# Router logits computed from un-normed residual rows, with the layer norm brought in afterwards

## What was changed

The rows that are turned and multiplied with the router are now the residual sums before the norm. The router's weights are multiplied by the norm's weight beforehand (on POOL), and per row the logit is made as `rstd * (row @ (g*W)) + (-mean*rstd) * sum(g*W) + sum(b*W) + bias`; the sums over features come from two DVE reductions and a small matmul against ones. The tile's turn stands in the middle of the next tile's output matmuls, its router matmuls behind them. The normed rows are written into the buffer of the tile before, and the next residual rows are loaded two tiles ahead rather than three. POOL applies weight and bias to the last row tile. The low part of the first expert's first weight unit moves from before the last logits to behind the table. The diff is cut: names of semaphores, sizes of constants and the transposing of the small vectors are left out.

```diff
@@ -305,6 +309,17 @@
                         eng.wait_ge(S("sample_conv"), 2 * c + 1)
                         eng.tensor_scalar(tail, tail, pcol(COL_CB + c), None, ALU.add).then_inc(S("sample_conv"), 1)
 
+        routed_w = wrt.rearrange("p (k c) -> p k c", k=KD)
+        shifted_w = mix[:, :, 0:NG + NE]
+
+        def resid(i):
+
+            return trow[(i + 2) % 3][0:rows_of(i)]
+
+        def normed_row(i):
+
+            return trow[(i + 1) % 3][0:rows_of(i)]
+
         def out_bank(i, h):
             return ((3, 7), (0, 1))[i % 2][h]
 
@@ -431,6 +446,9 @@
                 at += n
             sp.dma_start(vec_rows[at:at + 3 * CC, 1, :], conv_c_w[0].rearrange("t (c p) -> (t c) p", p=P)
                          ).then_inc(S("vectors_in"), 16)
+            for c_, src in ((COL_G1, ln1_g), (COL_B1, ln1_b)):
+                sp.dma_start(vec_rows[c_:c_ + KD, 1, :], src[0].rearrange("(c p) -> c p", p=P)
+                             ).then_inc(S("vectors_in"), 16)
             for h in range(2):
                 sp.dma_start(hist_a[0:120, h, :], st_a[0, 4 * h:4 * h + 4].rearrange("b t c -> (b t) c")
                              ).then_inc(S("states_in"), 16)
@@ -493,21 +511,19 @@
             load_t(0)
             sp.wait_ge(S("short_conv"), 2 * CC)
             load_t(1)
-            load_t(2)
             for i in range(NT):
                 sp.wait_ge(S("x1_ready"), i + 1)
                 M = rows_of(i)
-                sp.dma_start(x1_dram[i * P:i * P + M, :], trow[(i + 2) % 3][0:M]).then_inc(S("x1_stored"), 16)
-                sp.dma_start(acc_dram[i * P:i * P + M, :], trow[(i + 2) % 3][0:M]).then_inc(S("sum_stored"), 16)
+                sp.dma_start(x1_dram[i * P:i * P + M, :], normed_row(i)).then_inc(S("x1_stored"), 16)
+                sp.dma_start(acc_dram[i * P:i * P + M, :], normed_row(i)).then_inc(S("sum_stored"), 16)
                 if i == 0:
-                    sp.dma_start(x1_dram[TOK:TOK + P, :], trow[2]).then_inc(S("pad_stored"), 16)
-                    sp.dma_start(acc_dram[TOK:TOK + P, :], trow[2]).then_inc(S("pad_stored"), 16)
+                    sp.dma_start(x1_dram[TOK:TOK + P, :], normed_row(0)).then_inc(S("pad_stored"), 16)
+                    sp.dma_start(acc_dram[TOK:TOK + P, :], normed_row(0)).then_inc(S("pad_stored"), 16)
                     sp.wait_ge(S("pad_stored"), 32)
-                if i + 3 < NT:
+                if i + 2 < NT:
                     sp.wait_ge(S("x1_stored"), 16 * (i + 1))
                     sp.wait_ge(S("sum_stored"), 16 * (i + 1))
-                    sp.wait_ge(S("x1_turned"), i + 1)
-                    load_t(i + 3)
+                    load_t(i + 2)
                 if i == 0:
 
                     for u in range(4):
@@ -671,6 +687,16 @@
             short_conv(2)
 
 
+            def over_columns(col_):
+                return pcB[:, col_:col_ + KD].rearrange("p (k o) -> p k o", o=1).to_broadcast((P, KD, NG + NE))
+            pool.wait_ge(S("mix_lo"), 1)
+            pool.wait_ge(S("router_in"), 64)
+            pool.wait_ge(S("vectors_ready"), 2)
+            pool.tensor_tensor(shifted_w, routed_w, over_columns(COL_B1), ALU.mult).then_inc(S("router_scaled"), 1)
+            pool.wait_ge(S("router_scaled"), 1)
+            pool.tensor_tensor(routed_w, routed_w, over_columns(COL_G1), ALU.mult).then_inc(S("router_scaled"), 1)
+
+
             own2 = Tally(S("route_consts"))
             pool.wait_ge(S("mix_lo"), NT)
             for dst, n, base, step, mult in ((ig, P, 0, 1, 0), (it, NTAB, 0, 1, 0), (tokid[:, 0:NT], NT, -TOK, P, 0),
@@ -682,6 +708,13 @@
 
             pool.memset(epso, EPS / ALPHA ** 2).then_inc(S("tail_eps"), 1)
             pool.memset(carrier[:, 1:2], 0.0).then_inc(S("y_copied"), 1)
+            n_last = normed_row(NT - 1)
+            pool.wait_ge(S("x1_normed"), NT)
+            pool.wait_ge(S("ln1_rows"), 48)
+            pool.tensor_tensor(n_last, n_last, bc_g1[0:NS], ALU.mult).then_inc(S("x1_scaled"), 1)
+            pool.wait_ge(S("x1_scaled"), NT)
+            pool.tensor_tensor(n_last, n_last, bc_b1[0:NS], ALU.add).then_inc(S("x1_ready"), 1)
+
             pool.wait_ge(S("y_copied"), 1)
             pool.wait_ge(S("pad_stored"), 32)
             pool.wait_ge(S("sum_stored"), 16 * NT)
@@ -978,27 +1011,24 @@
                 act.activation(by_row(u, h), raw_rows(u), ACT.Copy).then_inc(S("unit_hi"), 1)
             for i in range(NT):
                 M = rows_of(i)
+                act.wait_ge(S("out_multiplied"), i + 1)
                 if i + 2 < NT:
-                    act.wait_ge(S("out_multiplied"), i + 1)
                     mix_hi(i + 2)
                 if i == NT - 1:
-                    act.wait_ge(S("out_multiplied"), NT)
                     hi_unit(0, 0)
+                    turn_copy(i)
                 act.wait_ge(S("stats1"), i + 1)
                 act.activation(sd[i % 2][0:M], mv[i % 2][0:M, 1:2], ACT.Sqrt, bias=epsc[0:M]).then_inc(S("stdev1"), 1)
-                if i == NT - 1:
-                    turn_copy(i - 1)
                 act.wait_ge(S("norm1"), 2 * (i + 1))
-                r = trow[(i + 2) % 3][0:M]
-                act.activation(r, r, ACT.Identity, bias=nmr[i % 2][0:M], scale=rstd[i % 2][0:M]
+                if i > 0:
+                    act.wait_ge(S("x1_turned"), i)
+                act.activation(normed_row(i), resid(i), ACT.Identity, bias=nmr[i % 2][0:M], scale=rstd[i % 2][0:M]
                                ).then_inc(S("x1_normed"), 1)
-                if 0 < i < NT - 1:
-                    turn_copy(i - 1)
-
-            for u in (1, 2):
+                if i < NT - 1:
+                    turn_copy(i)
+
+            for u in (1, 2, 3):
                 hi_unit(0, u)
-            turn_copy(NT - 1)
-            hi_unit(0, 3)
             act.wait_ge(S("logits_less"), 1)
             act.activation(g36[4], g36[3], ACT.Exp).then_inc(S("exps"), 1)
             act.wait_ge(S("logits_less"), 2)
@@ -1153,6 +1183,11 @@
             wo_lo(dve, 3)
             dve.memset(L[:, NT - 1, :], 0.0).then_inc(S("logits_cleared"), 1)
             dve.wait_ge(S("ln1_rows"), 48)
+            dve.wait_ge(S("router_scaled"), 2)
+            dve.wait_ge(S("misc_done"), len(jobs))
+            for h, w_ in enumerate((routed_w, shifted_w)):
+                dve.tensor_reduce(wsums[:, h * 20:(h + 1) * 20], w_.rearrange("p k c -> p c k"), AX, ALU.add
+                                  ).then_inc(S("router_sums"), 1)
 
             def stats(i, r, sem):
                 q, M = i % 2, r.shape[0]
@@ -1173,11 +1208,20 @@
             def logits(i):
                 M = rows_of(i)
                 dve.wait_ge(S("routed"), i + 1)
-                dve.tensor_tensor(L[0:M, i, :], bank(6, NG + NE, M), brt[0:M], ALU.add).then_inc(S("logits"), 1)
+                dve.wait_ge(S("logit_shift"), i + 1)
+                dve.scalar_tensor_tensor(L[0:M, i, :], bank(6, NG + NE, M), rstd[i % 2][0:M], L[0:M, i, :],
+                                         ALU.mult, ALU.add).then_inc(S("logits"), 1)
+
+            def logit_shift(i):
+
+                q, M = i % 2, rows_of(i)
+                dve.wait_ge(S("norm1"), 2 * (i + 1))
+                dve.scalar_tensor_tensor(L[0:M, i, :], rshift[0:M], nmr[q][0:M], brt[0:M], ALU.mult, ALU.add
+                                         ).then_inc(S("logit_shift"), 1)
 
             for i in range(NT):
                 M = rows_of(i)
-                r = trow[(i + 2) % 3][0:M]
+                r, n = resid(i), normed_row(i)
                 dve.wait_ge(S(f"x_again{i % 3}"), 16 * (i // 3 + 1))
                 dve.scalar_tensor_tensor(r, r, ALPHA, bc_bo[0:M], ALU.mult, ALU.add).then_inc(S("residual"), 1)
                 dve.wait_ge(S("residual"), i + 1)
@@ -1188,16 +1232,23 @@
                 dve.wait_ge(S("out_taken"), 2 * (i + 1))
                 stats(i, r, "1")
                 scales(i, "1")
+                if i == 1:
+                    dve.wait_ge(S("router_shift"), 1)
+                    dve.tensor_copy(rshift, bank(2, 2 * (NG + NE))[:, 0:NG + NE]).then_inc(S("shift_kept"), 1)
+                    dve.tensor_tensor(brt, bank(2, 2 * (NG + NE))[:, NG + NE:], brt, ALU.add).then_inc(S("shift_kept"), 1)
+                    dve.wait_ge(S("shift_kept"), 2)
+                    logit_shift(0)
+                if i > 0:
+                    logit_shift(i)
                 if i + 2 < NT:
                     mix_lo(dve, i + 2)
-                if i > 1:
-                    logits(i - 2)
-                dve.wait_ge(S("x1_normed"), i + 1)
-                dve.tensor_tensor(r, r, bc_g1[0:M], ALU.mult).then_inc(S("x1_scaled"), 1)
-                dve.wait_ge(S("x1_scaled"), i + 1)
-                dve.tensor_tensor(r, r, bc_b1[0:M], ALU.add).then_inc(S("x1_ready"), 1)
-            logits(NT - 2)
-            lo_unit(dve, 0, 0)
+                if i > 0:
+                    logits(i - 1)
+                if i < NT - 1:
+                    dve.wait_ge(S("x1_normed"), i + 1)
```

(48 more changed lines are left out.)

## The program it belongs to

```python
x = layer_norm(DEEPNORM_ALPHA * x + m, ln1_g, ln1_b)          # m: the mixer's output projection
g_logits = xt @ w_rg + b_rg                                   # 4 groups
e_logits = xt @ w_re + b_re                                   # 16 experts
g_idx = argmax(g_logits); top_v, top_i = top_k(e_logits[group g_idx], 2)
gate = softmax(top_v) * softmax(g_logits)[g_idx]
for e in range(16):
    y += gate[:, e] * ((silu(xt @ w_gate[e]) * (xt @ w_up[e])) @ w_down[e])
x = layer_norm(DEEPNORM_ALPHA * x + y, ln2_g, ln2_b)
```

## The kernel as it stood

| what | us |
|---|---|
| time before, median of 3 runs (range) | 891.27 (889.16 to 891.5) |
| span of the profiled execution | 888.4 |
| PE busy; DVE busy; ACT busy; GpSimd (POOL) busy | 819.6; 593.0; 442.0; 353.3 |
| output matmuls of the last tile end at | 351.14 |
| first expert matmul starts at | 383.78 |
| DVE adds residual to both halves of the last tile (L1186) | 1.29 |
| DVE statistics of the last tile (L1160, L1162) | 1.28 + 0.21 |
| ACT root, DVE reciprocal and product (L988, L1168, L1170) | 0.29 + 0.16 + 0.16 |
| ACT norms the last tile (L993); DVE weight, bias (L1196, L1198) | 1.22; 1.21, 1.21 |
| ACT copies 8 transposed blocks of 128 rows; of 32 rows (L973) | 1.00; 0.39 |
| PE transposes the last tile (L1386); multiplies it with the router (L1558) | 1.06; 1.06 |
| PE multiplies tile 7 with the router: in the row of tiles; after the last tile | 1.86; 3.60 |
| a POOL subtraction over 128x1024 elements (L577), mean | 2.41 |

### Profiler output for the unedited kernel

One profiled execution on the slowest core, in us unless ns is written; L12 is line 12 of the kernel. 1 busy time (PEld: TensorE's weight loads), 2 busy tenths in 40 slices (PEclk: granted clock), 3 DMA queues, 4 the chain that ended last, 5 costly groups with the idle time before them and its releaser, 6 DMA issues.

```text
span 888.4 us, 12833 instructions
## 1 busy us (share of the span) xinstructions
PE 819.6 (92%) x4258; PEld 712.6 (80%) x4259; DVE 593.0 (67%) x737; ACT 442.0 (50%) x495; POOL 353.3 (40%) x315
## 2 busy tenths in 40 slices
PE   6999999999999999389999999999999999999930
PEld 6999999998788886278887878888888888888820
DVE  4099999966675564899888983139821541956287
ACT  5211232546632222538898884248923543857143
POOL 1423564472000000057765554236632442655354
PEclk9999999999999999589999999999999999999975
DMA  8211111103547321759999998239982473892466
GB/s 293 55 48 47 48 47 48 34 14 115 217 181 284 131 95 78 163 223 361 390 384 376 370 392 311 47 62 357 391 270 40 128 268 60 291 374 45 93 194 239
DMA packets 61502, 167.96 MB, mean 189 GB/s; under 512 B 8531, under 2 KB 27183, under 8 KB 57382
## 3 DMA queue, kind: packets, MB, share of 16 engines
q1 hardware_dynamic: 52406, 144.64, 44.2%
q0 software_dynamic: 9072, 23.01, 12.0%
HBM read 145.01 MB, written 28.83 MB: 196 GB/s over the span
## 4 chain that ended last, share of the span: by engine, by line
PE 83%; DVE 9%; DMA 5%; issue 2%; ACT 1%; SPq 0%; ACTq 0%; DVEq 0%
PE PS L1655 29%; PE PS L1408 20%; PE PS L1672 14%; PE PS L1587 10%; PE PS L1386 5%; DMA RAW<-in_w_up 4%; PE PS L1558 2%; DVE C L1160 2%; PE PS L1435 1%; PE PS L1475 1%; DVE BIG L344 1%; DVE RAW L1325 1%; PE PS L1539 1%; DVE BIG L403 1%; DMA F<-in_x_prompt 1%
## 5 line engine op out<-in xcount | busy, mean ns | idle before, releaser
L1655 PE MATMUL PS<-BIG,TH 128*128 128x512 f32 x1248 | 296.1, 393 | 1.7 <-issue 1.7
L1655 PEld LDWEIGHTS PS<-BIG,TH 128*128 128x128 f32 x1248 | 233.5, 189 | 49.6 <-issue 1.8
L1408 PE MATMUL PS<-BIG,WD 128*128 128x352 f32 x1080 | 177.3, 325 | 0.0
L1408 PEld LDWEIGHTS PS<-BIG,WD 128*128 128x128 f32 x1080 | 174.9, 188 | 0.9
L344 DVE TENSOR_TENSOR BIG<-RAW,BIG 128x2048 fp32r<-128x2048 f32 x64 | 145.0, 2288 | 21.9 <-ACT BIG L978 21.9
L1672 PE MATMUL PS<-WD,TH 128*128 128x512 f32 x624 | 155.7, 399 | 3.1 <-DVE TH L1362 3.1
L1672 PEld LDWEIGHTS PS<-WD,TH 128*128 128x128 f32 x624 | 113.6, 189 | 25.6 <-issue 3.2
L978 ACT ACTIVATE BIG<-RAW 128x2048 fp32r<-128x2048 f32 x64 | 119.2, 1908 | 18.4 <-PE PS L1587 7.9
L296 DVE SCALAR_TENSOR_TENSOR PS<-RAW,C,PS 128x512 f32<-128x512 f32 x174 | 115.3, 742 | 0.0
L1587 PE MATMUL PS<-BIG,WD 128*128 128x512 f32 (+1 forms) x432 | 100.6, 392 | 1.8 <-DVE BIG L403 1.8
L1587 PEld LDWEIGHTS PS<-BIG,WD 128*128 128x128 f32 (+1 forms) x432 | 76.7, 179 | 22.6 <-issue 1.3
(11 more groups left out here) (216 smaller groups left out, 878.6 us busy)
## 6 DMA issues: line engine op xcount, KB each, us to landing
RAW<-in_w_gate SPq DMA_DIRECT2D x64, 512.0 KB, 6.6
RAW<-in_w_up SPq DMA_DIRECT2D x64, 512.0 KB, 10.7
MIX<-in_w_down SPq DMA_DIRECT2D x32, 1024.0 KB, 11.0
F<-in_w_in SPq DMA_DIRECT2D x17, 512.0 KB, 4.0
F<-in_x_prompt SPq DMA_DIRECT2D x10, 512.0 KB, 4.7
x_rows<-F SPq DMA_DIRECT2D x9, 512.0 KB, 2.7
sum_rows<-F SPq DMA_DIRECT2D x9, 512.0 KB, 3.6
RAW<-in_w_out SPq DMA_DIRECT2D x4, 1024.0 KB, 6.3
```

What stands on the lines that cost most here:

```text
L1408: mm = pe.matmul(bank(3 * q + g, GRP), win[:, q, ws, c, :], xT[:, xs_, c, g * GRP:(g + 1) * GRP], start=(c == 0 and ws + xs_ == 0), stop=( ...
L1655: mm = pe.matmul(bank(h), xe[:, xs_, c, :], w, start=(c == 0 and xs_ + ws == 0), stop=(c == KD - 1 and xs_ == 1))
```

## Measured

Slower: a run takes 1.8% more time than it did.

| kernel | median us (range, runs) | ratio to before, 95% interval |
|---|---|---|
| before | 891.05 (889.16 to 891.5, 4) | 1 |
| changed | 906.41 (905.87 to 907.99, 4) | 1.0175 [1.0157, 1.0193] |

The change makes the kernel 15.4 us slower. The forecast was 892.0 us, between 889.0 and 894.8.

What follows compares the result with a forecast made beforehand. PE was taken to bound the output stage, then a serial DVE chain up to the first expert matmul. Terms: -4.8 + 2.6 + 0.8 + 2.25, about +0.8 us, giving 892.0 us, 8 times in 10 between 889.0 and 894.8.

Steps and rivals of the forecast that it cites:

- so the whole 2.25 us is added: Start of expert stage: PE's first expert pass already waits for low parts, so the first unit's, behind the table, adds 2.25 us.
- TensorE hardly waits behind the first expert matmul: Expert stage: from the first expert matmul on PE hardly waits, so the time moves by what that stage's start moves.
- POOL's work on the last rows seems to be hidden: Last row tile: POOL's weight and bias work, about 5 us, seems to add nothing to the time.
- the gain ahead of the choosing: Last output matmul to choosing: 10.6 us becomes about 5.8, 4.8 less; with PE's earlier work, choosing starts about 2.2 us sooner.
- the router pass and the turn that TensorE must now do earlier: Output stage: PE does one more turn and router pass before the last output matmul ends, costing 2.6 us.
- 0.8 us for the exponentials: After the choosing: ACT's conversions and table load make its exponentials end near 366.3, DVE wants them at 365.6; 0.8 us lost.
- The way to a longer time that the prediction named: Expert 0's last two units load later behind last-row stores some 5 us later; ACT waits, kernel ends near 895 us.

## Afterwards

### Why the prediction was wrong

**The main cause: a wait in a queue's program.** It makes some 12 of the 15.4 us that the kernel lost. The change moves one VectorE operation of 2.3 us, the low part of the first expert's first weight unit, from before the last logits to behind the table. The DMA queue's program waits for it before it loads the second expert's first unit, and the store of the gates is written behind that load. So the gates were stored at 388.3 us and not at 370.2. GpSimd, whose program gathers the gates first and the second tile's rows behind them, waited 17.2 us for the store; then the gates' gather, now beside weight loads, took 9.1 us where it had taken 3.5. TensorE idled 10.6 us for the second tile's rows and came back at a granted clock of 0.50. With the store alone put ahead of that load the kernel took 893.8 us where it had taken 906.4, a ratio to before of 1.0039 and not 1.0175, or 12.1 us less. With that one operation moved in the kernel before, and nothing else, the kernel took 903.0 us, a ratio of 1.0137, or 12.2 us more than before; with the store put ahead there too, 893.3 us, a ratio of 1.0023.

The prediction saw the moved operation and priced it at 2.25 us on VectorE's way to TensorE. That price was right within the noise: moved alone, with the gates out of the way, it cost 2.0 us (0.7 to 3.4). The step that failed is "so the whole 2.25 us is added": it looked at one consumer of the operation, TensorE, and not at the DMA queue, which also waits for it and has an unrelated store behind that wait; what it left out measured 10 to 12 us. With it failed the premise that TensorE hardly waits behind the first expert matmul: it waited 10.6 us, at the second tile.

**A second miss of 2 us: "POOL's work on the last rows seems to be hidden".** It ran beside VectorE's first small operations, and those stood still: a cast of 9 columns took 1.88 us and a product of 36 columns 2.32 us, each until a GpSimd operation of 2.35 us ended. With GpSimd's work cut to 8 columns both were 0.2 us and the kernel 2.3 us faster; with the same full work on VectorE itself, 2.0 us faster; both are compared with the kernel that has the store put ahead. The intervals of this last kernel and of the one that it is compared with overlap a little; in the traces the first expert matmul starts 1.4 us sooner. The Trainium skill has this on its page "SBUF — State Buffer", section "Who interferes with whom": casts in a two-port mode, and products with both inputs in SBUF, contend with GpSimd for a shared port pair, the later one is blocked for the whole instruction of the earlier, and on this chip reductions never contend. The trace agrees for the cast and the product, 1.88 and 2.32 us; an operation with one input in PSUM took its usual 0.23 us beside GpSimd. No run here tests the reductions.

**Right in kind, 0.7 us too large: the gain ahead of the choosing.** The sum had the way from the last output matmul to the choosing shrink from 10.6 to 5.8 us; it measured 5.4. It had 2.6 us for the router pass and the turn that TensorE must now do earlier; the last matmul ended 3.7 us later. Of the difference 0.46 us were already there when the output stage began, the small matmul for the sums adds up to 0.31 us, and a tile with the turn in its middle takes 0.06 us longer than one without, 13.60 us for 13.54. So the choosing began 1.5 us sooner, not 2.2.

**Right, but covered: 0.8 us for the exponentials.** The prediction had VectorE wait that long for ScalarE's exponentials. It did not show in the changed kernel, since GpSimd had held up VectorE by more; it showed, 0.81 us, as soon as GpSimd's work was short.

**The way to a longer time that the prediction named was another.** It had the loads of the down weights come late and hold up ScalarE, to 895 us. They came 5.7 us later, and ScalarE converted the last of them at 377.6, before the first gathered rows were turned at 381.3. But a load issued ahead of a gather went with a slower one in other kernels. With the first unit split early and so the second expert's first load, 1 MB, issued 3 us ahead of the first gather, that gather took 8.9 us, not 4.9, and the kernel 897.0 us. Where the gates were stored first and the load was made to wait for the gathered rows, a gather of 7.0 us went back to 4.7 us. That the two share something is inferred from these single traces.

**Sum of the measured parts.** Queue 12.1 us (changed kernel against the one with the store ahead; 10.1 us in the kernel before), low part 2.0 us, GpSimd 2.0 to 2.3 us; what is left, 1.0175 - 0.0136 - 0.0023 - 0.0026 = 0.999 of before, is the router change proper: some 0.9 us faster, less than its uncertainty. With two low parts made early, the gates stored first, the last rows on VectorE and the weight loads out of the first gather's way, the changed kernel took 0.9993 [0.9976, 1.001] of the time before, and the kernel before with the same side moves 1.0 [0.9986, 1.0015]. Computing the logits from un-normed rows takes 5.2 us out of the way behind the last tile, and pays 3.7 us of it ahead, in a stage where TensorE hardly waits.

### What to carry to other kernels

When an operation moves in its engine's program, list everything that waits for it, the DMA queue above all, and then read what stands behind each of those waits in its own program: here an operation of 2.3 us delayed another engine's store by 18 us and the kernel by 10 to 12. Work given to GpSimd while VectorE runs a chain of small operations on SBUF is not off the path; here two operations of 2.35 us cost 3.8 us on VectorE. And taking work out of the tail by doing it earlier is only worth the difference, if the engine that does it earlier is the one that bounds that stage.

### What the runs showed of the hardware

- VectorE operations of 0.17 and 0.20 us took 1.88 and 2.32 us beside a GpSimd product over 32 x 1,024 elements; an operation that reads PSUM took its usual 0.23 us there. The GpSimd product took 2.35 us, as long as one over 128 x 1,024 in the same kernel (2.41 us).
- The other way round too: with a VectorE subtraction over 128 x 2,048 elements already running (the low part put back ahead of the last logits), the GpSimd operation was shown with 3.46 us instead of 2.35.
- A gather of 128 rows of 4 KB (GpSimd's indirect DMA) was there 4.0 to 4.9 us after its issue in eleven kernels, and after 7.0 and 8.9 us in the two that had issued the second expert's first load, 1 MB, 10 and 3 us ahead of it. In one more kernel it took 5.5 us with no load near it, unexplained.
- The gates' gather took 3.5 us ahead of the weight loads, 6.0 us with one load of 1 MB issued just behind it, and 9.1 us among the loads.
- After TensorE's stall of 10.6 us six matmuls took 2.91 us at a granted clock of 0.50 (1.2 GHz), against 1.63 us at 1.00 (2.4 GHz) in the kernel without the stall; the granted clock of the stretch from 380 to 440 us was 0.81 and 0.89 in these two.
